# A hybrid decoder step: first tile scores ahead of the samples' first group, pick copies behind two softplus pairs, three combines on VectorE

## The diff under test

Three edits.

In memory attention (both layers) ACT asks for its table set at the start of the block, by `preload_act_table_set`. PE makes `scores(0)` after `turn_keys(3)` and ahead of `sample_scores(0)`; `maxima(0)` on DVE and `exponentials(0)` on ACT stand behind the evacuation of b = 3 and no longer of b = 5.

In the input projection, combines 2, 3 and 4 (four `tensor_tensor` operations, since the P5 entry makes two) go from POOL to DVE, one ahead of the second product's remainder and two behind the halves of a token remainder. POOL waits until these four are counted, and goes on with entries 5 and later.

In the stick phase POOL waits at the start for DVE's four copies to the matmul's format; the zeroing of `pick` comes behind `queries(0)`; DVE's pick copies come behind the two softplus pairs. The maskings of 12 operations become one each, with the mask broadcast over the heads, and the three waits that count them go from 13 to 2.

```diff
@@ -1449,6 +1449,7 @@
                                        accum_out=sums[:, t % 2, h:h + 1]).then_inc(s["ex"], 1)
+                act.preload_act_table_set("natural_log_exp_and_others")
                 act.wait_ge(memory.tail, TAIL)
@@ -1456,7 +1457,7 @@
                                    scale=c["vec"][:, 44 + i:45 + i]).then_inc(s["kev"], 1)
-                    if b == 5:
+                    if b == BL - 1:
                         exponentials(0)
@@ -1595,8 +1596,8 @@
                         turn_keys(g * BL + l)
-                        if g * BL + l == 4:
-                            scores(0)
+                    if g == 0:
+                        scores(0)
                     sample_scores(g)
@@ -2479,7 +2480,8 @@
             def _(gp):
-                for j in range(q.ahead + 1):
+                gp.wait_ge(q.combined, 4)
+                for j in range(5, q.ahead + 1):
                     q.combine(gp, j)
@@ -2540,9 +2542,12 @@
                     dve.tensor_copy(new[:, r % 2, :], aux[0][0:SAMPLES, 0:P]).then_inc(s["rowed"], 1)
+                q.combine(dve, 2)
                 q.remainder(dve, 2)
                     q.token_rest(dve, 5, n + 3, slice(n * SUB, (n + 1) * SUB))
+                q.combine(dve, 3)
+                q.combine(dve, 4)
                 q.remainder(dve, 3)
@@ -2876,7 +2881,7 @@
                     if b == 0:
-                        gp.wait_ge(s["nm"], 1 + HEADS)
+                        gp.wait_ge(s["nm"], 2)
                     n = 8 * b
@@ -2922,11 +2927,12 @@
-                gp.memset(pick[:, :, :], 0.0).then_inc(s["picked"], 1)
+                gp.wait_ge(s["tris"], 4)
                 gp.memset(qd[:, 0, :], 0.0).then_inc(s["zero"], 1)
                 queries(0)
+                gp.memset(pick[:, :, :], 0.0).then_inc(s["picked"], 1)
                 gp.memset(nsp[:, :, :], 0.0).then_inc(s["zero"], 1)
@@ -3047,7 +3053,7 @@
                     if e == ("N", 2):
-                        act.wait_ge(s["nt"], 1 + HEADS)
+                        act.wait_ge(s["nt"], 2)
                         act.activation(an[:, :, :], an[:, :, :], ACT.Exp).then_inc(s["na"], 1)
@@ -3149,17 +3155,16 @@
                     dve.wait_ge(s["zero"], 2)
-                    for h in range(HEADS):
-                        dve.tensor_tensor(nsp[0:SAMPLES, h, :], xn[:, h, :], c["keep_new"][:, :], ALU.mult
-                                          ).then_inc(s["nm"], 1)
+                    dve.tensor_tensor(nsp[0:SAMPLES, :, :], xn[:, :, :], c["keep_new"][:, :].unsqueeze(1).broadcast_to(
+                        [SAMPLES, HEADS, SAMPLES]), ALU.mult).then_inc(s["nm"], 1)
                     dve.wait_ge(s["nt"], 1)
-                    for h in range(HEADS):
-                        dve.tensor_tensor(an[:, h, :], an[:, h, :], c["neg_new"][:, :], ALU.add).then_inc(s["nt"], 1)
+                    dve.tensor_tensor(an[:, :, :], an[:, :, :], c["neg_new"][:, :].unsqueeze(1).broadcast_to(
+                        [SAMPLES, HEADS, SAMPLES]), ALU.add).then_inc(s["nt"], 1)
@@ -3203,14 +3208,14 @@
                     turn(0, x)
+                for t in range(2):
+                    softplus(t)
+                    low(t)
                 dve.wait_ge(s["picked"], 1)
                         dve.tensor_copy(pick[r, h, :], c["ident"][r, at:at + QW]).then_inc(s["picked"], 1)
-                for t in range(2):
-                    softplus(t)
-                    low(t)
                 for h in range(HEADS):
@@ -3366,7 +3371,7 @@
                     if m == 2:
-                        pe.wait_ge(s["nm"], 1 + HEADS)
+                        pe.wait_ge(s["nm"], 2)
                         pe.matmul(sbank[1][0:SAMPLES, 0:NC_], c["suffix"][0:SAMPLES, 0:SAMPLES],
                                   ).then_inc(s["nz"], 1)
```

## The program it belongs to

```python
D_MODEL, SEQ, DEC_BATCH, DEC_SEQ, PAST_LEN, PAGE_SIZE = 1024, 1024, 8, 4, 2048, 128
HEAD_DIM, SB_HEADS, MEM_HEADS, MEM_LEN = 128, 12, 4, 256

def merge_out(branch, gate, mq, mgate, mk, mv, g_q, w_out):      # both layers
    q = rms_norm(mq.reshape(B, T, MEM_HEADS, HEAD_DIM), g_q)
    s = jnp.einsum('bqhd,bmhd->bhqm', q, mk) * (HEAD_DIM ** -0.5)
    p = jax.nn.softmax(s, axis=-1)
    mo = jnp.einsum('bhqm,bmhd->bqhd', p, mv).reshape(B, T, MEM_WIDTH)
    y = jnp.concatenate([branch * jax.nn.silu(gate), mo * jax.nn.silu(mgate)], axis=-1)
    return y @ w_out

def sb_block(q_blk, qpos_blk, k, v, kpos, bias):                 # layer 1, prompt and samples
    z = jnp.einsum('bqhd,bkhd->bhqk', q_blk, k) * (HEAD_DIM ** -0.5) + bias
    mask = kpos[None, :] < qpos_blk[:, None]
    log_beta = jax.nn.log_sigmoid(z)
    log_rem = jnp.where(mask, log_beta - z, 0.0)
    later = lax.cumsum(log_rem, axis=3, reverse=True) - log_rem
    a = jnp.where(mask, jnp.exp(log_beta + later), 0.0)
    return jnp.einsum('bhqk,bkhd->bqhd', a, v)

for i in range(2):
    hp, hs = rms_norm(xp, norm_g[i]), rms_norm(xs, norm_g[i])
    zp, zs = hp @ w_in, hs @ w_in            # combined projection of the layer
    br_p, br_s = pool_mix(...) if i == 0 else stick_breaking(...)   # samples: pages of the past, then new tokens
    xp = xp + merge_out(br_p, gate_p, mq_p, mg_p, mk_p, mv_p, mem_q_g[i], w_out[i])
    xs = xs + merge_out(br_s, gate_s, mq_s, mg_s, cache_mem_k[i], cache_mem_v[i], mem_q_g[i], w_out[i])
```

## The kernel as it stood

| what | us |
|---|---|
| median of 3 runs | 2295.1 |
| lowest and highest of them | 2293.45, 2296.3 |
| the profiled execution | 2285.26 |
| its span | 2283.6 |
| memory attention, layer 0 | 508 to 577 |
| memory attention, layer 1 | 1418 to 1488 |
| start of the stick phase, to its first new-token sums | 1489 to 1525 |

### One profiled run, no edit

The page is one execution under the profiler, slowest core; times in us unless marked ns, Lnnn a source line. Parts: engine busy times, 40 slices in busy tenths (PEclk is TensorE's granted clock), DMA queues, the critical chain, the costliest instruction groups (busy, mean ns, idle before and its releaser), DMA issues. The chain is left out here.

```text
span 2283.6 us, 47130 instructions
## 1 busy us (share of the span) xinstructions
PE 2138.9 (94%) x18613; PEld 1777.6 (78%) x18613; DVE 1365.7 (60%) x2121; ACT 1033.0 (45%) x2119; POOL 433.7 (19%) x543
## 2 busy tenths in 40 slices
PE   7799999998999789999999998869999999998999
PEld 7799899886688679999999998655565555554786
DVE  6845677436422464334444442578888888874784
ACT  7524233215311244333333343447877777776332
POOL 0542233102000043222222221221212212010000
PEclk9899999999999989999999999979999999999999
DMA  8223212235635643334443334878999999997733
GB/s 292 91 85 94 81 48 80 72 130 206 230 106 159 195 145 104 113 97 139 141 124 94 95 113 170 297 271 345 404 409 399 410 407 399 410 350 272 293 111 149
DMA packets 277082, 464.46 MB, mean 203 GB/s; under 512 B 31426, under 2 KB 192142, under 8 KB 276846
## 3 DMA queue, kind: packets, MB, share of 16 engines
q1 hardware_dynamic: 268766, 432.32, 53.5%
q0 software_dynamic: 8000, 29.10, 3.4%
q10 hardware_dynamic: 96, 0.02, 0.0%
HBM read 382.92 MB, written 78.43 MB: 202 GB/s over the span
## 5 line engine op out<-in xcount | busy, mean ns | idle before, releaser
L365 PE MATMUL h_bank<-h_t_hi,h_w 128*128 128x264 f32 x1568 | 453.3, 289 | 25.5 <-DVE h_t_lo L322 17.1
L367 PE MATMUL h_bank<-h_t_hi,h_w 128*128 128x264 f32 x1568 | 447.3, 285 | 0.0
L366 PE MATMUL h_bank<-h_t_lo,h_w 128*128 128x264 f32 x1568 | 447.1, 285 | 0.0
L365 PEld LDWEIGHTS h_bank<-h_t_hi,h_w 128*128 128x128 f32 x1568 | 297.1, 190 | 26.9 <-issue 23.0
L366 PEld LDWEIGHTS h_bank<-h_t_lo,h_w 128*128 128x128 f32 x1568 | 297.5, 190 | 0.0
L367 PEld LDWEIGHTS h_bank<-h_t_hi,h_w 128*128 128x128 f32 x1568 | 297.5, 190 | 0.0
L365 PE MATMUL p_bank<-h_t_hi,h_w_hi 128*128 128x264 f32 x896 | 258.1, 288 | 12.5 <-DVE h_t_lo L322 9.7
L367 PE MATMUL p_bank<-h_t_hi,h_w_lo 128*128 128x264 f32 x896 | 255.8, 286 | 0.0
L366 PE MATMUL p_bank<-h_t_lo,h_w_hi 128*128 128x264 f32 x896 | 255.5, 285 | 0.0
L276 DVE TENSOR_TENSOR h_w<-l_w,h_w 128x512 fp32r<-128x512 f32 x164 | 127.3, 777 | 163.8 <-ACT h_w L269 162.5
L365 PEld LDWEIGHTS p_bank<-h_t_hi,h_w_hi 128*128 128x128 f32 x896 | 170.0, 190 | 13.6 <-issue 12.3
(11 more groups left out here) (404 smaller groups left out, 4716.9 us busy)
## 6 DMA issues: line engine op xcount, KB each, us to landing
ar_arena<-in_cache_sb_k_dram SPq DMA_DIRECT2D x73, 768.0 KB, 11.1
bf_vpage<-in_cache_sb_v_dram SPq DMA_DIRECT2D x64, 768.0 KB, 10.8
b_vpage<-in_cache_sb_v_dram SPq DMA_DIRECT2D x64, 768.0 KB, 10.4
l_w<-in_w_in_sb_dram SPq DMA_DIRECT2D x55, 512.0 KB, 4.6
l_w<-in_cache_sb_k_dram SPq DMA_DIRECT2D x36, 768.0 KB, 11.5
l_w<-in_w_in_pool_dram SPq DMA_DIRECT2D x32, 512.0 KB, 4.2
bf_kpage<-in_cache_sb_k_dram SPq DMA_DIRECT2D x19, 768.0 KB, 10.4
z_w<-in_w_out_dram SPq DMA_DIRECT2D x20, 512.0 KB, 7.5
```

Source lines behind the costliest of these rows:

```text
L365: pe.matmul(out, w_hi, t_hi, start=kk == 0 and x in ("P1", "P2", "P5"), stop=False, skip_group_check=True)
L366: pe.matmul(out, w_hi, t_lo, start=False, stop=False, skip_group_check=True)
L367: ins = pe.matmul(out, w_lo, t_hi, start=False, stop=kk == K2 - 1, skip_group_check=True)
```

## On the chip

Run time went down by 0.51%.

The changed kernel takes 2279.4 us (median of 6 runs, 2278.33 to 2282.53); the kernel before 2294.06 (6 runs, 2285.17 to 2296.3). The ratio is 0.9949, 95% interval 0.9932 to 0.9965: some 11.7 us faster, between 8 and 15.6 (the two medians alone lie 14.7 apart). Forecast were 7.4 us and 2287.7. The side is right, the time lies in the range (2278.5 to 2294.0), and the forecast gain of 7.4 lies just outside the interval: more was won.

What follows compares the result with a forecast made beforehand. A chain of barrier-separated phases was taken as the bound, each edited place with its own limit. Attention -6.1 and +1.8, input projection 0 and stick phase -3.1 made -7.4 us, to 2287.7; range 2278.5 to 2294.0.

Steps and rivals of the forecast that it cites:

- Layer 0, -6.1: Layer 0's attention: second sample scores start 4.5 us sooner and take 1.93, not 3.48; bounds -4.8 to -6.9.
- The preload: Attention: the table loads at the block's start, none before the exponentials; if it loads there anyway, layer 0 gains only 4.8.
- rival 2: Attention: the table still loads before the exponentials, so layer 0 gives -4.8, not -6.1; 2289.0 us, chance 0.05.
- Layer 1, +1.8: Layer 1's attention: PE's 6.2 us gain is lost waiting for values, and slow matmuls add 1.7; bounds -6.2 to +3.5.
- I take the landing as unmoved: Layer 1's attention: values issued 6.2 us sooner still land when they did, behind seven key pages; PE waits 6.4.
- Rival 1: Layer 1's attention: values land sooner and the gain stays, -6.2 for +1.8; 2279.7 us, chance 0.16.
- Input projection, 0: Input projection: the third product's column load gives back whatever earlier products win or lose; bounds +0.8 to -0.8.
- Stick phase, -3.1: Stick phase start on DVE: bias operations 1.6 us sooner, two masks 0.77 less each; bounds -0.5 to -5.0.
- The meeting of the first softplus with POOL's query copies: Stick phase: the port lock could hold one of the two for the other's one instruction; the sum has nothing for it.
- Rivals 3 and 4: 3: stick phase gives nothing, layer 1 costs 3.5, 2292.0 us, chance 0.15; 4: paged stage 3% slower, 2299.7, chance 0.08.
- The sum: Whole kernel: -6.1 + 1.8 + 0 - 3.1 = -7.4 us, laid on the median 2295.1 to give 2287.7.

Runs made afterwards that it cites:

- e4: The kernel before, unchanged, profiled and timed once more beside the others: 2293.25 us, ratio 1.0003.
- e7: The kernel before plus the attention edit in both layers, without the table-set request at the block's start: 2288.50 us, ratio 0.9984.
- e6: The kernel before plus the memory attention edit in layer 1 alone: 2293.94 us, ratio 0.9998.
- e8: The changed kernel with three of layer 1's seven key pages issued ahead of the second group's values, four behind: 2272.73 us, 0.9914 of the kernel before.
- e9: The changed kernel with POOL's zeroing of daw and the second qd put behind DVE's bias operations: 2281.48 us, 0.9947 of the kernel before.
- e1: The kernel before plus only the memory attention edit (order and preload, both layers): 2284.74 us, ratio 0.9969.
- e2: The kernel before plus only the stick phase's edits: 2286.81 us, ratio 0.9977.
- e3: The kernel before plus only the input projection's four adds moved from POOL to DVE: 2292.72 us, ratio 1.0002.

## Afterwards

### Why the prediction was right, and where it was off

**Layer 0, -6.1.** Right step by step. From the first matmul of the phase (507.95 and 508.66) the second sample scores start 18.57 and 14.04 behind it: -4.53, forecast -4.5; they last 1.93 for 3.48: -1.55, as forecast. What the sum left out stands later in the phase. Near its end PE waits 2.05 us in both kernels. In the profile of the kernel before (first fence) the matmuls behind this wait ran fast, in that of the changed kernel (second fence, and the window of its first group) slow:

```profile
567.93 2.05 PE L1657 MATMUL a_bank<-a_pT,mem_mv 128*128 128x128 f32 x16 [2.05 <-ACT a_pT L1404]
...
573.43 2.02 PE L1657 MATMUL a_bank<-a_pT,mem_mv 128*128 128x128 f32 x16 [0.83 <-ACT a_pT L1404]
```

```profile
559.46 1.04 PE L1644 MATMUL a_bank<-c_ident,a_e 128*128 128x128 f32 x8
562.55 3.67 PE L1658 MATMUL a_bank<-a_pT,mem_mv 128*128 128x128 f32 x16 [2.05 <-ACT a_pT L1404]
...
569.66 3.52 PE L1658 MATMUL a_bank<-a_pT,mem_mv 128*128 128x128 f32 x16 [0.83 <-ACT a_pT L1404]
```

```profile
562.00:566.00 4.00, 3.45 (x16) 3.45 (x17) 1.46 (x3) 1.01 (x3) 1.81 (x2) 0.57 0.02 4
```

At a granted clock of 0.57, near the lower of its two levels (1.2 of 2.4 GHz), the first 16 matmuls took 3.67, and 2.05 in the kernel before; the last 16 took 3.52 and 2.02. So this execution kept 3.4 of the 6.1 us (70.31 to 66.90). The slow end is no mark of the edit: e4, the kernel before, ended slow too (76.62). The six profiles without the edit in layer 0 have 72.0 us for the phase on average (70.3 to 76.6), the six with the edit and its table request 66.3 (64.4 to 69.0): 5.6 less.

**The preload.** Right: rival 2 falls with the load at 508.62, and e7 shows its price, 1.27 us on PE.

**Layer 1, +1.8.** The mechanism was right and the size off. PE waits for the values, 4.53 us and not 6.4, and the slow matmuls behind it cost the 1.7 that were forecast. The step that failed is "I take the landing as unmoved": counted from the phase's first matmul the last values landed some 2 us sooner (PE went on at 49.98, before at 52.03). The pages ahead of them came sooner as well: the last one landed 42.1 us behind that matmul, before 43.6 (1461.3 in the earlier trace rows). In the kernel before, too, the values were in line behind the pages; their first, issued at 1455.65, landed at 1462.7, 1.4 behind the last page (last column: us from issue to landing):

```profile
a_values<-in_cache_mem_v_dram SPq DMA_DIRECT2D x1, 512.0 KB, 7.1
```

So the order in the queue was read rightly, and the whole queue had moved by some 1.5 us, which the sum took as fixed. The phase is as long as it was (71.79 and 71.74), and e6 has +0.6 +- 0.7. Rival 1, the gain kept whole, falls; e8 shows that it is the order in the queue that takes it. The Trainium skill's rule of ring order ("DMA: Bandwidth & Descriptors", section "Queues, rings and completion order") agrees with the landings 1.3 apart.

**Input projection, 0.** Right: 1.46 won at one product, 1.60 lost at the next, and no difference in time. As forecast, it is the column load that sets the third product. In the changed kernel this load, issued at 796.94, landed 13.8 later, at 810.8, and the product starts at 811.90; before, 813.8 and 814.95: 1.1 us behind the landing in both.

```profile
l_w<-in_w_in_sb_dram SPq DMA_DIRECT2D x1, 512.0 KB, 13.8
```

**Stick phase, -3.1.** Right to 0.4: the bias operations 1.8 sooner (forecast 1.6), the masks 0.75 each (forecast 0.77); DVE's row of work is 3.4 sooner by the end of the second mask. PE's first new-token sums come 4.2 sooner (35.51 to 31.29). PE's last wait ahead of them ends 3.4 sooner, counted from the phase's first matmul (before, then the changed kernel):

```profile
1523.11 1.51 PE L3304 MATMUL b_krow<-ar_arena,b_qd 128*32 128x128 f32 x24 [2.88 <-ACT b_kev L3005]
```

```profile
1518.15 0.86 PE L3309 MATMUL b_krow<-ar_arena,b_qd 128*32 128x128 f32 x24 [0.63 <-ACT b_kev L3011]
```

The other 0.8 is the granted clock: from here to the sums the same matmuls took 1.86 us at a granted clock of 0.50 and 1.07 at 1.00. The Trainium skill's exclusive lock for a whole instruction ("SBUF — State Buffer", section "SBUF: two separate sides") fits the pick copies beside POOL's zeroings, and e9 shows that the zeroings hold them. The meeting of the first softplus with POOL's query copies, which was weighed by the same rule, cost nothing in the row (0.29 at 1491.95, as at 1498.38 in the kernel before).

**Rivals 3 and 4.** The stick phase gave its gain, and the paged stage behind the sums shows no new pace: 585.1 us in the profile of before, 583.8 in that of the changed kernel, and 581.6 to 590.0 in the seven profiles without a stick edit.

**The sum.** Read in these two profiles at the places that the prediction named, the parts make -6.1 + 0.1 + 0.1 - 3.4 = -9.3 (layer 0's 1.55 of it is clock). The two spans differ by 5.6 only, since in the second the slow end of layer 0's attention took 2.7 back, and the front and the last phase, which weren't edited, were 0.7 and 1.5 longer. In the runs the parts add up: e1, e2 and e3 make -4.7 - 3.3 - 0.8 = -8.8 at equal clock, where the changed kernel has -8.4 +- 1.0, and -7.1 - 5.3 + 0.5 = -11.9 in time, where it has -11.7. At equal clock layer 0 gave 1.3 less than forecast (-4.8 for -6.1, which had 1.55 of clock in it), and layer 1 cost 1.2 less (+0.6 for +1.8). These two misses cancel, so that the attention's total came out near its forecast (-4.7 for -4.3) is in part luck. Beyond the two slow stretches that it priced, the forecast had no term for the clock; the mean clock is 0.976 for 0.972, and what goes from 8.4 to 11.7 lies in it or in the noise. That the clock was low for less of the time because some of PE's waits were gone is likely, but not shown, and how much belongs to which wait was not settled.

### What to carry to other kernels

A gain at one wait counts only up to the next wait that is set by something else: follow it there before adding it up; here the same edit was worth some 5 to 6 us in one layer and nothing in the other, where seven pages stood ahead of four small loads in one queue. When a moved step runs into such a queue, ask what is urgent in it: moving four pages behind the values gave some 6 us more. And a single profile of a kernel with many waits is one draw: before comparing two, look at their mean clocks.

### What the runs showed of the hardware

- The granted clock differs from execution to execution of the same program: 2283 to 2302 us at mean clocks of 0.979 to 0.967, some 1.3 us for each 0.001. In these profiles it was low behind waits of PE such as 2.05, 4.53 and 4.78 us, but not in each execution behind the same ones (2.05 us of wait in front of 3.67 us of matmuls in one profile, of 2.05 in another).
- POOL's zeroing of a large tile holds DVE's small float32 copies (3.12 us for eight beside two zeroings, 1.06 without) and its casts (1.64 for 0.22), but not its turns (0.97 beside the zeroing of `qd`, 0.96 elsewhere) nor the low part of a softplus with its two inputs (0.43 beside `daw` at 1493.96, 0.42 in the kernel before at 1500.39, without).
- An add of 128x512 took 1.27 us on POOL and 0.69 on DVE, and beside each other both were slower: the two remainders of 128x1056 took 4.57 together beside POOL's adds in the kernel before, and 1.26 each in the changed one; POOL's adds beside them took 1.60 to 2.29.
